# Own tiles in groups of four, x tiles in a row, and GLA heads 2 and 3 closed ahead of key pair 0

### Which function is being tuned?

```python
h = x + W_out[ GLA_group(n1(x)) ++ DilatedAttn_group(n1(x)) ]
x' = h + PEER(n2(h));  out = RMSNorm_final(x')

proj = einsum('bsd,de->bse', n1(x), w_in)
gq, gk, gv, gr, gdf, gdb, aq, ak, av = split(proj)    # GLA q, k, v, output gate, decay gates; attention q, k, v
o = rms_norm(gla(gq, gk, gv, decay_f) + flip(gla(flipped, decay_b)))     # 4 heads, dk 128, dv 256
gla_out = o * silu(gr)
att = rms_norm(merge of three dilated bands with ALiBi over aq, ak, av)  # 16 heads of 64
# PEER: per token 8 heads x 16 of 16384 experts: rows of peer_u (dots) and of peer_v (weighted sum)
```

### What was edited?

It reorders the tiles from the last gate tiles on. Written out, before: `gr1 x4, aq0 x2, av1, xt, aq0, xt, aq0, xt, aq1 x2, xt, aq1 x2, av1, gv0 x2, av1, gv0 x2, av1, gv1 x2, ak, gv1 x2, ak, og`; after: `gr1 x4, aq0 x4, av1, xt x4, aq1 x4, av1, gv0 x4, av1, av1, gv1 x4, ak, ak, og`. ScalarE and VectorE close GLA heads 2 and 3 ahead of the exponential and the counting of pair 0; TensorE turns them at step 1 of the second key tile (was step 7), and pair 0's logits, transposes and values stand at steps 2, 7 and 14 of it, as those of the other pairs in theirs (before: behind the third `gv1` tile, and at steps 5 and 12).

```diff
-ORDER = (... + ["gr1"] * 4 + ["aq0", "aq0", "av1"]
-         + ["xt", "aq0"] * 2 + ["xt", "aq1", "aq1"] * 2 + ["av1", "gv0", "gv0"] * 2 + ["av1", "gv1", "gv1", "ak", "gv1", "gv1"]
+ORDER = (... + ["gr1"] * 4 + ["aq0"] * 4 + ["av1"]
+         + ["xt"] * 4 + ["aq1"] * 4 + ["av1"] + ["gv0"] * 4 + ["av1", "av1"] + ["gv1"] * 4 + ["ak"]
          + ["ak", "og", "ak", "og", "oa", "ak", "og", "oa", "oa", "og"] + ["ab"] * 4
...
@@ ScalarE
             value_rows(1)
+            head_squares(1)
+            head_rows(1)
             split(M_AK[1])
-            head_squares(1)
             exps(0)
-            head_rows(1)
             split(M_AK[2])
@@ TensorE, between
-                elif m == M_AK[1] and k == 7:
+                elif m == M_AK[1] and k == 1:
                     turn_heads(1)
                 for a in range(ALONE - 1):
-                    if m == M_AK[a + 1] and k == 2 and a:
+                    if m == M_AK[a + 1] and k == 2:
                         pair_a(a)
-                    if m == M_AK[a + 1] and k == (7 if a else 5):
+                    if m == M_AK[a + 1] and k == 7:
                         pair_b(a)
-                    if m == M_AK[a + 1] and k == (14 if a else 12):
+                    if m == M_AK[a + 1] and k == 14:
                         pair_c(a)
@@ TensorE, after
-                elif m == M_GV[1][2]:
-                    pair_a(0)
@@ VectorE
             gla_out(0)
+            head_inverse(1)
             rest(M_AK[1])
             take_keys(0)
             bias(0)
-            head_inverse(1)
+            gla_out(1)
             count_probs(0)
-            gla_out(1)
             rest(M_AK[2])
```

More of the change, by code:

```diff
@@ L53 @@
 LAST = QUARTER - 1
-ORDER = (["av0"] * 4 + ["gate", "gk"] + ["gq"] * 4 + ["gk", "gr0", "gr0"] * 2 + ["gk"] + ["gr1"] * 4 + ["aq0", "aq0", "av1"]
-         + ["xt", "aq0"] * 2 + ["xt", "aq1", "aq1"] * 2 + ["av1", "gv0", "gv0"] * 2 + ["av1", "gv1", "gv1", "ak", "gv1", "gv1"]
+ORDER = (["av0"] * 4 + ["gate", "gk"] + ["gq"] * 4 + ["gk", "gr0", "gr0"] * 2 + ["gk"] + ["gr1"] * 4 + ["aq0"] * 4 + ["av1"]
+         + ["xt"] * 4 + ["aq1"] * 4 + ["av1"] + ["gv0"] * 4 + ["av1", "av1"] + ["gv1"] * 4 + ["ak"]
          + ["ak", "og", "ak", "og", "oa", "ak", "og", "oa", "oa", "og"] + ["ab"] * 4
```

### Where does the old version spend its time?

One profiled execution on the slowest core, in us unless ns is written; L12 is line 12 of the kernel. 1 busy time (PEld: TensorE's weight loads), 2 busy tenths in 40 slices (PEclk: granted clock), 3 DMA queues, 4 the chain that ended last, 5 costly groups with the idle time before them and its releaser, 6 DMA issues.

```text
span 778.9 us, 6791 instructions; the slowest of 8 cores (765.8 to 778.9 us)
## 1 busy us (share of the span) xinstructions
PE 585.4 (75%) x2654; PEld 317.6 (41%) x2654; DVE 359.4 (46%) x615; ACT 142.4 (18%) x187; POOL 198.9 (26%) x165
## 2 busy tenths in 40 slices
PE   5999999999999999999882075555555555555665
PEld 4786666786778769744431021111111111111111
DVE  3975576243223342164388988344333343433101
ACT  4836463322043121011201010000000000000101
POOL 0110011000000000000524828854444434444000
PEclk9889999889999998898796576566555666657899
DMA  8995755968778479996899999999999999999996
GB/s 265 340 339 207 220 170 210 312 235 277 263 233 272 166 245 320 344 339 223 270 340 342 340 340 332 343 343 341 325 342 344 342 338 331 343 344 341 322 347 218
DMA packets 32722, 231.85 MB, mean 298 GB/s; under 512 B 3681, under 2 KB 3825, under 8 KB 5041
## 3 DMA queue, kind: packets, MB, share of 16 engines
q0 software_dynamic: 19152, 137.37, 51.9%
q1 hardware_dynamic: 13250, 93.61, 36.2%
q10 hardware_dynamic: 288, 0.43, 0.2%
HBM read 230.87 MB, written 0.52 MB: 297 GB/s over the span
## 4 chain that ended last, share of the span: by engine, by line
PE 50%; another core or an unknown queue 15%; DMA 14%; DVE 13%; issue 3%; POOL 2%; ACT 1%; SPq 0%; DVEq 0%; POOLq 0%; ACTq 0%
DMA late<-peer_u,vbuf 9%; PE psum L796 8%; PE psum L1161 5%; DVE late L1611 4%; DVE ring L1611 4%; DMA late<-peer_v,vbuf 3%; PE psum L736 3%; PE psum L818 3%; PE psum L738 3%; PE psum L737 3%; PE psum L768 3%; PE psum L769 3%; PE psum L770 3%; PE psum L807 2%
## 5 line engine op out<-in xcount | busy, mean ns | idle before, releaser
L1161 PE MATMUL psum<-ring,late 128*64 128x512 f32 x328 | 123.2, 896 | 122.4 <-DMA ring<-peer_v,vbuf 79.4
L1161 PEld LDWEIGHTS psum<-ring,late 128*64 128x64 f32 x328 | 27.2, 184 | 219.5 <-DMA ring<-peer_v,vbuf 129.6
L1611 DVE SCALAR_TENSOR_TENSOR late<-late 128x2048 f32<-128x2048 f32 x27 | 61.7, 2290 | 70.8 <-DMA late<-peer_u,vbuf 70.8
L491 POOL DMA_INDIRECT ring<-peer_v,vbuf x41 | 67.8, 1653 | 89.5 <-PE psum L1161 58.0
L1182 DVE TENSOR_TENSOR w_parts<-ring,w_parts 128x2048 fp32r<-128x2048 f32 x23 | 52.7, 2291 | 64.0 <-ACT w_parts L503 63.9
L1611 DVE SCALAR_TENSOR_TENSOR ring<-ring,late 128x2048 f32<-128x2048 f32 x23 | 52.4, 2289 | 47.9 <-DMA ring<-peer_u,vbuf 47.9
L1161 PE MATMUL psum<-ring_more,late 128*64 128x512 f32 x112 | 38.9, 835 | 23.5 <-DMA ring_more<-peer_v,vbuf 23.5
L503 ACT CAST w_parts<-ring 128x2048 fp32r<-128x2048 f32 x24 | 45.6, 1902 | 51.9 <-PE psum L770 22.5
L697 ACT ACTIVATE vbuf<-vbuf 128x16 f32<-128x16 f32 x4 | 0.9, 216 | 284.7 <-DVE late L1611 259.0
L736 PE MATMUL psum<-act,w_parts 128*128 128x512 f32 (+1 forms) x128 | 49.2, 384 | 0.0
L768 PE MATMUL psum<-w_parts,act 128*128 128x512 f32 x96 | 41.8, 435 | 8.2 <-DVE w_parts L1296 7.7
(11 more groups left out here) (254 smaller groups left out, 943.4 us busy)
## 6 DMA issues: line engine op xcount, KB each, us to landing
ring<-weights SPq DMA_DIRECT2D x68, 1024.0 KB, 10.8
late<-weights SPq DMA_DIRECT2D x7, 1024.0 KB, 10.7
ring<-x_tok SPq DMA_DIRECT2D x4, 1024.0 KB, 9.7
ring_more<-weights SPq DMA_DIRECT2D x4, 1024.0 KB, 14.7
ring<-x_t SPq DMA_DIRECT2D x3, 1024.0 KB, 18.4
ring<-weights SPq DMA_DIRECT2D x2, 512.0 KB, 9.3
ring<-gate_w SPq DMA_DIRECT2D x1, 1024.0 KB, 25.6
late<-sub_keys POOLq DMA_DIRECT2D x1, 1024.0 KB, 11.7
```

Of the source, the lines that this page charges most:

```text
L491: pool.indirect_dma_start(buffer(n), None, peer_u if what == "u" else peer_v, bass.IndirectOffsetOnAxis(experts[:, r:r + 1], 0)).then_inc( ...
L1161: last = nc.tensor.matmul(psum[OWN * e:OWN * (e + 1), H_BANKS[i]], spread[:, b % 2, k], v_rows[:, BLOCK * c:BLOCK * (c + 1)], start=False, ...
L1611: nc.vector.scalar_tensor_tensor(out=row, in0=row, scalar=1.0, in1=n2, op0=ALU.mult, op1=ALU.mult, accum_out=dots[:, r:r + 1]).then_inc(s_ ...
```

### How fast was the old version?

| | |
|---|---|
| median of 3 runs | 776.0 us (775.13 to 816.77) |
| profiled execution, its own time | 780.66 us |
| span of the slowest core (core 1) | 778.9 us |
| spans of all cores | 765.8 to 778.9 us |
| busy on core 1: TensorE / VectorE / ScalarE / GpSimd | 75% / 46% / 18% / 26% |
| mean granted clock of TensorE, core 1 | 0.805 |
| DMA, over the span | 231.85 MB, mean 298 GB/s |

### What was expected?

The prediction took TensorE to bound the kernel between about 100 and 350 us. Fewer switches (1.0 us), pair 0's logits (about 0.3 us) and the transposes' wait (0.33 us and as much again) were summed to about 1.8 us: 774.5 us, range 769 to 781.

### Faster or slower?

The edit hardly moved the run time (+0.46%).

The changed kernel took 780.57 us (median of 15 executions, 777.16 to 783.12) against 776.12 us for the kernel before on the same chip: 1.0046 times its time, 95% interval 1.0026 to 1.0067, which is 3.6 us more. The ratio leaves out executions in which one die ran over 1% longer than the other at a lower granted clock, so it is not that of the two medians. The profiled execution of the changed kernel took 779.76 us, with a span of 778.0 us on core 0. That is no longer than the profiled execution of the kernel before (780.66 us), which was itself 4.5 us above that kernel's median. By core the pair does show the loss: seven of the eight spans are longer in the changed kernel (by 1.2 us on core 0, 3.8 and 5.4 us on cores 2 and 3, 0.4 to 4.4 us on cores 4 to 7), and only that of core 1, the slowest before, is shorter, by 1.1 us. So the traces have to be read by stage and core.

A forecast was written before the change was run, and what follows sets the result against it.

The forecast's parts named there:

- a regrouped mix: TensorE's clock, 0.90 of full in this stretch: reordered tiles could lose or regain a few of about 5 us.
- the strongest way to a slower end: Eight own tiles in a row and denser x tiles hold the clock low longer, 25 us more at 0.81: 781 us.
- Its 5 us lost to a clock of 0.90 over 50 us: TensorE's granted clock, 0.90 of full in this stretch, was put at about 5 us of its 50.
- the cost of switching between raw float32 tiles and split tiles: From second gate group to keys: 0.2 us per run of own tiles, nine runs before, four after, 1.0 us saved.
- the logits of key pair 0: They stood alone at 0.91 us; inside a key tile the same work costs about 0.3 us less.
- the head transposes' wait: Ahead of the head transposes, 0.33 us idle and about as much again in refilling would go.
- No new waits: Split x tiles would be ready 1 us or more ahead; the key-tile chain takes 6.2 us against 8.4 us of tile.
- A saving reaches the end: Gathers start only once the query tiles behind this stretch are through, so a microsecond saved here should reach the end.

### Why was the prediction wrong?

**Main cause of the measured outcome.** The kernel got 3.6 us slower (1.0046, 1.0026 to 1.0067) on a chip where TensorE's granted clock falls to 0.81 and comes back several times, and the cause, as far as the traces go, is more time at that clock. From the first tile of the second GLA gate group (`gr1`) to the last kind of key tile (`ab`), which holds all that was reordered, the trace of the new order has 76 us at low clock on every core of die 0, against 46 us on two and 15 us on the other two before, and 28 to 29 us on the cores of die 1, against none. On a chip whose clock stayed at full in this stretch the very same change was faster, 766.42 us against 769.62 us (0.9963, 0.9948 to 0.9977), and on a third one the cores of the die at full clock ended 2.6 us earlier. So the order is better and the clock that it was granted was worse. That the new order itself brought the extra falls rests on one trace of each kernel on one chip; a drift of that chip between the two is not excluded.

**The sizes fit.** At full clock this stretch takes 153.8 us before and 151.05 us after the change. It is longer by 0.14 us for each microsecond at low clock: (160.1 - 153.8) / 46, (156.0 - 153.8) / 15, (161.6 - 151.05) / 76 and (155.1 - 151.05) / 29 all give 0.14. For cores 2 and 3: 61 us more at low clock times 0.14 is 8.5 us, less 2.75 us saved, is 5.8 us; the traces show 5.6 us. For die 1, 28 to 29 us more gives 4.0 less 2.75, 1.2 us; the traces show 1.0 to 1.3 us. To turn a saving of 2.75 us into a loss of 3.6 us, some 45 us more at low clock are needed, which lies between the 30 us of cores 0 and 1 and the 61 us of cores 2 and 3. That the typical timed execution had that much is an inference: clocks by stage exist only for the one profiled execution of each kernel, and that pair does not show the loss in its slowest cores (780.66 and 779.76 us), because the profiled execution of the kernel before had 15 us more at low clock just behind the stretch on its slowest cores and was 4.5 us above its median. Two things speak for the inference. Seven of the eight cores ended later in the changed kernel, also in this pair. And in each of its 17 executions with core times the slowest core was on die 0, the die with more low clock in the trace (median of a core 776.9 us, against 769.6 us on die 1 and 763.3 us for the same kernel on the chip at full clock).

**The step that failed: the clock was left out of the sum.** The prediction said that a regrouped mix "could lose or regain a few" microseconds, and took nothing for it; the centre of 774.5 us held saved matmul time alone, so it forecast a gain. The term was about plus 6 us there (3.6 + 2.75), and the time came out at 780.57 us, at the upper edge of the range of 769 to 781 us. What the prediction gave as the strongest way to a slower end, more time at the lower clock, is what the traces show; that eight float32 tiles in a row and the denser x tiles bring it, as it said, is not shown. It stood as the unlikely case. Its time of 781 us came close by luck: its 25 us more at 0.81 would cost 25 x 0.14 = 3.5 us, less its own saving of 1.8 us, so about 778 us and not 781; the measured loss needs some 45 us. Its 5 us lost to a clock of 0.90 over 50 us were over-sized in the same way: 0.90 is about 26 us at 0.81, which cost 3.7 us.

**The saving was real, and under-sized.** The prediction had 1.8 us; its own terms (1.0, 0.3 and 0.33 with as much again) add up to 2.0 us, and its centre lay only 1.5 us under the 776.0 us. The traces at full clock show 2.75 us. It took the cost of switching between raw float32 tiles and split tiles at 0.2 us for each run of float32 tiles that goes. With only the attention-query tiles in fours and the x tiles in a row, which takes away three runs, the stretch was shorter by 1.05 us on all eight cores, so 0.35 us each, if the runs are all of it. The rest of the change by itself takes away two runs, moves the logits of key pair 0 into a key tile and removes the head transposes' wait; it was worth 1.75 us. With two runs at 0.35 us, about 1.05 us is left for the other two, where the prediction had 0.3 and 0.7 us; nothing measured them apart.

**No new waits: right.** That no new wait would come held: TensorE had no gap at all between the first `gr1` and the first `ab` tile on any core in any of the three traces of the whole change, and the wait of 0.33 us ahead of the head transposes was gone. Adjacent key tiles and four x tiles in a row were fed in time.

**A saving reaches the end: right.** The prediction said that a microsecond saved ahead of the gathers ends the kernel a microsecond earlier. On the third chip's die at full clock, 2.75 us less in the stretch gave 2.6 us less at the end of the span.

**Why the clock falls more often: open.** The falls of the new order began at 161 us amid the x tiles, and at 189, 219 and 241 us (core 2), 1 to 12 us behind the end of a group of four float32 tiles. DMA was also more uneven: a share of 0.36 between 177 and 189 us (0.95 before), 0.95 in the next window. But on the chip at full clock the same kernel had the same groups and an uneven DMA load as well (shares from 0.39 to 0.99) without a fall, so neither suffices by itself there. What brings the falls on the first chip was not isolated, nor which part of the change. Holding the loads back one by one starved TensorE (1.0391 and 1.0368 times the time of the kernel before, for the changed kernel and the kernel before) and told nothing on it.

The Trainium skill, page "TensorE: Matmul & The Clock Gate", section "Seeing it yourself", describes a peak-current limiter that takes a whole die to 13/16 of the clock once three of its cores run dense matmuls, depending on the data, and holds it while the load lasts. The level agrees with the 0.81 of the windows here. That it takes the whole die does not: in the trace of the kernel before, the falls at 158 and 190 us were on cores 0 and 1 and not on 2 and 3. Nor did it hold here while the load lasted: each fall in the stretch ended after about 15 us on die 0 (4 to 9 us on die 1) with TensorE still fully busy. And on the chip at full clock it did not come, with all eight cores as busy.

### What carries over to other kernels?

When TensorE is busy throughout and its granted clock shows windows of 0.81, put the clock into the sum: count the time at low clock of each core, take its price from rows at both levels (here 0.14 us a microsecond), and let it widen the range or move the centre. Here a reorder of the same matmuls went with 76 us at low clock where there had been 46, 15 or none. Compare at least two chips before a change of a few tenths of a percent is kept or dropped: the same edit was 0.37% faster on one and 0.46% slower on another. Grouping tiles of one kind saved about 0.35 us here for each run of float32 tiles that went, that is for a switch in and a switch out.

### What was not expected of the hardware?

The granted clock in one stretch of one kernel differs from chip to chip and die to die: from 120 to 290 us the changed kernel had five falls on each core of a die on one chip, none on any core of a second, and on a third a mean of 0.87 over 166 us on core 2 while core 4 had 1.00:

```profile
135.00:301.00 166.00, 166.00 (x956) 0.87 0.73 237
```

```profile
127.00:278.00 151.00, 151.00 (x957) 1.00 0.79 260
```

The first is core 2 of the changed kernel on the third chip, the second core 4 in the same execution: the same instructions from `gr1` to `ab`, 166 against 151 us. In this stretch the falls came in pairs of cores: on cores 0 and 1, 2 and 3, 4 and 5, 6 and 7 they began and ended within 0.3 us of each other in every trace with loads as in this kernel or the one before, while the pairs of one die differed (in the trace of the kernel before, three falls on cores 0 and 1 and one on cores 2 and 3).
